# Seven block products instead of eight in the MLP up projections, in a phase of their own

## The chip, the cores and the metric

The kernel runs on one core of a Trainium2 chip. The core has TensorE (matmuls, PE in the profile, their weight loads PEld), VectorE (DVE), ScalarE (ACT), GpSimd (POOL) and SyncE (SP, which here only issues DMAs). The metric is the device time of one execution in microseconds, the median of the runs shown.

## The reference

One inference step of a decoder trunk of two layers, in fp32. The activation x has 1024 features and 1056 tokens (1024 of a prompt, 32 of eight sampled sequences). Each layer has a mixer with an output projection, and an MLP; the change touches the MLP alone.

```python
D_MODEL = 1024
D_FF = 4 * D_MODEL
...
        x = x + mix.astype(dt)
        h = rmsnorm(x, p['norm_mlp'][layer])
        x = x + (jnp.square(jax.nn.relu(h @ p['mlp_up'][layer])) @ p['mlp_down'][layer]).astype(dt)
```

## The kernel before

Everything lies feature by token: x is 8 tiles (KC) of 128 features by T = 1056 tokens. A product works on NT = 3 strips of TC = 352 tokens, one PSUM bank each. Full precision is made of fp32r parts: each operand is split into a high part (the value rounded to fp32r) and a low part (what is left), and each product is three matmuls, w_hi by h_hi, w_hi by h_lo and w_lo by h_hi. The weight tiles (128 outputs by 1024 inputs, 512 KB) come through one buffer, w_raw, and GpSimd splits them, high and low part in an instruction each (L232, L234).

The hidden features of the MLP are 32 tiles. They are taken in pairs: an up pair computes two tiles over 8 k tiles and 3 strips (L696), VectorE takes max(., 0) times the row's rstd out of PSUM (L788), ScalarE squares it and rounds it to the high part (L758, L748), VectorE makes the low part (L776), and a down group multiplies these two tiles with their part of the down weights (L718) and adds 24 chunks (8 feature tiles by 3 strips) to x (L803). Up pairs and down groups alternate: the up products of pair g + 1 are computed before the down products of pair g, so a group's u has a whole stage to be made. A loop runs over the body; head and tail are written out. Six PSUM banks go round (RING).

The norm ahead of the MLP is the class Ahead. Its operand is x times the gain; the row's rstd comes later, at L788. While the output projection adds its last results to x, ScalarE and VectorE make high and low parts of each feature tile as soon as it is whole, and sum the squares (L554); after 72 matmuls of the head TensorE adds these sums over the partitions (L581), ScalarE takes the root (L531, L534).

Of the kernel before, what the change touches and what calls it, by code (L numbers as in the profile page):

```python
# [486 lines left out]
class Ahead:  # L487


    def __init__(self, K, name, gain, out, act):  # L490
# [8 lines left out]
    def act(self, act):
# [3 lines left out]
        def square(k, c):  # L503
            m = NT * k + c
            if k == 0:
                dst = self.acc[:, c]
            else:
                dst = self.sq[:, m % 2]
                if m >= NT + 2:
                    act.wait_ge(*at(f"dve.{n}.acc{m - 2}"))  # L510
            act.activation(dst, K.x[:, k, c * TC:(c + 1) * TC], ACT.Square).then_inc(s.sem, s.step(f"act.{n}.sq{m}"))

        for k in range(KC - 1):
            act.wait_ge(*at(f"dve.{self.out}.add{k}.{NT - 1}"))
            act.activation(self.hi[:, k], K.x[:, k], ACT.Copy, scale=K.column(self.gain, k))\
                .then_inc(s.sem, s.step(f"act.{n}.hi{k}"))
            if k < KC - 3:
                for c in range(NT):
                    square(k, c)
        k = KC - 1  # L520
        for c in range(NT):
            cols = slice(c * TC, (c + 1) * TC)
            act.wait_ge(*at(f"dve.{self.out}.add{k}.{c}"))
            act.activation(self.hi[:, k, cols], K.x[:, k, cols], ACT.Copy, scale=K.column(self.gain, k))\
                .then_inc(s.sem, s.step(f"act.{n}.hi{k}.{c}"))
        for k in (KC - 3, KC - 2, KC - 1):
            for c in range(NT):
                square(k, c)
        for c in range(NT):
            act.wait_ge(*at(f"pe.{n}.sum{c}"))  # L530
            act.activation(self.rstd[:, c], K.psum[:, 6 + c % 2, 0:TC], ACT.Ln, bias=K.derived[:, 0:1], scale=1.0 / D)\  # L531
                .then_inc(s.sem, s.step(f"act.{n}.ln{c}"))
            act.wait_ge(*at(f"act.{n}.ln{c}"))
            act.activation(self.rstd[:, c], self.rstd[:, c], ACT.Exp, scale=-0.5).then_inc(s.sem, s.step(f"act.{n}.rms{c}"))  # L534
# [3481 lines left out]
```

## Time and profile before

| | |
|---|---|
| timed runs | 3446.45, 3441.04, 3446.22 us |
| median | 3446.22 us |
| profiled execution, first to last instruction | 3447.1 us |
| TensorE busy, weight loads busy | 3318.1 us (96%), 3153.9 us (91%) |
| VectorE, GpSimd, ScalarE busy | 1829.4 us (53%), 999.0 us (29%), 828.4 us (24%) |
| matmuls | 30180 |

The page gives no other time for the profiled execution than its span, which is 0.9 us over the median. The busy time of TensorE counts overlapping matmuls once and says little of how dense they are: the distance from one start to the next does. The MLPs lie at about 1286 to 2031 us and 2694 us to the end.

### The profile page before, as it was taken

What the parts mean: (1) busy time and instruction counts of PE and PEld (TensorE: products, weight loads), DVE (VectorE), ACT (ScalarE), POOL (GpSimd) and SP (SyncE); (2) the same over time, 40 slices, a digit from 0 to 9 for tenths busy, and PEclk for the clock granted to TensorE, in tenths of its full rate; (3) what the DMA queues carried; (4) which work ended last, traced back from release to release, by engine and by line L of the source; (5) the groups of instructions that cost most, each with busy time, mean ns of one, the idle gap of its engine ahead of it and who ended that gap; (6) DMA issues with size and microseconds to landing.
All of it is one profiled execution on the core that took longest, in us unless ns stands there. A gap on an engine that the chain in (4) does not pass through costs nothing.

```text
span 3447.1 us, 74524 instructions
## 1 busy us (share of the span) xinstructions
PE 3318.1 (96%) x30180; PEld 3153.9 (91%) x30180; DVE 1829.4 (53%) x2984; ACT 828.4 (24%) x1751; POOL 999.0 (29%) x448
## 2 busy tenths in 40 slices
PE   7999889999999999999999989999999999999998
PEld 6998768888887899999999989999989999999998
DVE  5113864665666564444444474565556644444446
ACT  3344133333233222111111142222212211111112
POOL 3322210110013044333344423222212443333332
PEclk9999899999999999999999999999999999999999
DMA  5113630010012011111111111211231111111111
GB/s 167 57 62 99 192 114 12 23 35 15 24 35 85 27 53 50 49 43 43 49 49 49 43 37 50 70 57 60 73 125 35 56 49 43 43 49 43 43 49 69
DMA packets 81982, 200.20 MB, mean 58 GB/s; under 512 B 9225, under 2 KB 42677, under 8 KB 81625
## 3 DMA queue, kind: packets, MB, share of 16 engines
q1 hardware_dynamic: 37360, 121.39, 10.6%
q10 hardware_dynamic: 44392, 75.42, 6.4%
q8 instruction: 186, 3.05, 0.4%
q14 instruction: 44, 0.35, 0.0%
HBM read 166.57 MB, written 32.57 MB: 58 GB/s over the span
## 4 chain that ended last, share of the span: by engine, by line
PE 80%; DVE 5%; issue 1%; DMA 1%; ACT 1%; ACTq 0%; POOL 0%; DVEq 0%
PE psum L696 21%; PE psum L247 21%; PE psum L718 20%; PE psum L2117 2%; PE psum L3131 2%; PE psum L2134 1%; PE psum L1905 1%; PE psum L2091 1%; PE psum L2171 1%; PE psum L2104 1%; PE psum L2033 1%; PE psum L2137 1%; DVE s_sc L1571 1%; DMA act_lo<-c_lo 1%; DVE c_ks L3373 0%
## 5 line engine op out<-in xcount | busy, mean ns | idle before, releaser
L232 POOL TENSOR_TENSOR w_hi<-w_raw,derived 128x1024 fp32r<-128x1024 f32 x215 | 422.5, 1965 | 2284.0 <-PE psum L247 1327.3
L247 PE MATMUL psum<-act_hi,w_hi 128*128 128x352 f32 x2088 | 704.1, 337 | 28.8 <-DVE act_lo L342 12.1
L247 PE MATMUL psum<-act_hi,w_lo 128*128 128x352 f32 x2088 | 677.4, 324 | 0.0
L247 PE MATMUL psum<-act_lo,w_hi 128*128 128x352 f32 x2088 | 676.7, 324 | 0.0
L234 POOL TENSOR_TENSOR w_lo<-w_raw,w_hi 128x1024 fp32r<-128x1024 f32 x215 | 544.1, 2531 | 16.9
L803 DVE TENSOR_TENSOR x<-x,psum 128x352 f32<-128x352 f32 x768 | 387.3, 520 | 245.2 <-PE psum L718 240.6
L718 PE MATMUL psum<-ff_u_hi,w_hi 128*128 128x352 f32 x1536 | 496.6, 323 | 0.0
L696 PE MATMUL psum<-act_hi,w_hi 128*128 128x352 f32 x1536 | 495.9, 323 | 0.0
L718 PE MATMUL psum<-ff_u_lo,w_hi 128*128 128x352 f32 x1536 | 495.0, 322 | 0.0
L718 PE MATMUL psum<-ff_u_hi,w_lo 128*128 128x352 f32 x1536 | 494.8, 322 | 0.0
L696 PE MATMUL psum<-act_lo,w_hi 128*128 128x352 f32 x1536 | 492.3, 321 | 0.0
L696 PE MATMUL psum<-act_hi,w_lo 128*128 128x352 f32 x1536 | 492.0, 320 | 0.0
L247 PEld LDWEIGHTS psum<-act_hi,w_hi 128*128 128x128 f32 x2088 | 397.0, 190 | 57.8 <-issue 14.9
L247 PEld LDWEIGHTS psum<-act_lo,w_hi 128*128 128x128 f32 x2088 | 398.4, 191 | 2.2
L247 PEld LDWEIGHTS psum<-act_hi,w_lo 128*128 128x128 f32 x2088 | 397.9, 191 | 0.0
L758 ACT ACTIVATE ff_u<-ff_r 128x352 f32<-128x352 f32 x192 | 95.8, 499 | 1141.3 <-DVE ff_r L788 1141.1
L788 DVE SCALAR_TENSOR_TENSOR ff_r<-psum,nf_rstd 128x352 f32<-128x352 f32 x192 | 100.7, 525 | 475.2 <-PE psum L696 468.9
L718 PEld LDWEIGHTS psum<-ff_u_hi,w_lo 128*128 128x128 f32 x1536 | 289.5, 188 | 0.0
L718 PEld LDWEIGHTS psum<-ff_u_lo,w_hi 128*128 128x128 f32 x1536 | 289.1, 188 | 0.4
L718 PEld LDWEIGHTS psum<-ff_u_hi,w_hi 128*128 128x128 f32 x1536 | 289.0, 188 | 0.4
L696 PEld LDWEIGHTS psum<-act_lo,w_hi 128*128 128x128 f32 x1536 | 288.6, 188 | 0.2
L696 PEld LDWEIGHTS psum<-act_hi,w_hi 128*128 128x128 f32 x1536 | 288.1, 188 | 0.2
(470 smaller groups left out, 4440.3 us busy)
## 6 DMA issues: line engine op xcount, KB each, us to landing
w_raw<-weights SPq DMA_DIRECT2D x215, 512.0 KB, 3.3
s_cache<-cache_a ACTq DMA_DIRECT2D x32, 512.0 KB, 6.9
kv<-a_qkv ACTq DMA_DIRECT2D x12, 528.0 KB, 2.7
x<-x_in ACTq DMA_DIRECT2D x8, 528.0 KB, 5.1
y<-end_y SPq DMA_DIRECT2D x12, 352.0 KB, 2.4
c_S_s<-state_c ACTq DMA_DIRECT2D x8, 512.0 KB, 3.5
s_c<-c_S_s ACTq DMA_DIRECT2D x8, 512.0 KB, 2.7
out_raw<-mix ACTq DMA_DIRECT2D x7, 528.0 KB, 7.5
```

The lines of the kernel that those rows point to most:

```text
L232: pool.tensor_tensor(hi, raw, self.zeros, ALU.add).then_inc(s.sem, s.step())
L234: pool.tensor_tensor(lo, raw, hi.bitcast(F32), ALU.subtract).then_inc(s.sem, s.step())
L247: last = pe.matmul(out, w[:, k, :], h[:, k, cols], start=(start and k == ks[0] and m == 0), stop=(stop and k == ks[-1] and m == 2))
L696: last = pe.matmul(out, w[j][:, k, :], h[:, k, cols], start=(k == 0 and t == 0), stop=(k == KC - 1 and t == 2))
L718: last = pe.matmul(out, w[j][:, k, :], u[:, 2 * g + j, cols], start=(j == 0 and q == 0), stop=(j == 1 and q == 2))
L758: act.activation(self.u[:, m % 2], self.r[:, m % 2], ACT.Square)\
L788: dve.scalar_tensor_tensor(out=self.r[:, m % 2], in0=K.psum[:, (chunk + m) % self.RING, 0:TC], scalar=0.0, in1=self.norm.rstd[:, c], op0=A ...
L803: dve.tensor_tensor(K.x[:, k, cols], K.x[:, k, cols], K.psum[:, (chunk + t) % self.RING, 0:TC], ALU.add)\
L1571: dve.tensor_reduce(self.sc[:, g, 16 * q:16 * q + 16], self.prod[:, g].rearrange("p t (h x) -> p (t h) x", h=HEADS_A), AX.X, ALU.add)\
L1905: pe.matmul(ps[:, B.of(f"{i}.{name}{c}"), 0:TC], K.half_ones[:, :], src[:, c * TC:(c + 1) * TC], start=True, stop=True).then_inc(s.sem, s. ...
L2117: last = pe.matmul(ps[other, B.of(f"{i}.T{m}_{G}e{e}"), j * 64:j * 64 + 64], self.L[r, e, j], self.YX[r, e, 0, j], start=True, stop=True)
L3131: last = pe.matmul(ps[64 * half:64 * half + 64, bank, 64 * b:64 * b + 64], k[:, t], q[:, t], start=True, stop=True)
```

## The change

An up pair (two tiles of hidden features, now 0 to 15 of `PAIRS`, in the code w) is seen as a product of 2 x 2 blocks: its weights are split by tile (two) and by inputs (two halves of 512), the activation by inputs (two halves) and by tokens (two halves of 528). The eight block products are replaced by seven of sums and differences of blocks (Winograd's form of Strassen's scheme). P1 and P2 use blocks as they are; P6, P7, P5 use sums of weights S2, S3, S1 and of activations T2, T3, T1; P3 uses S4, P4 uses T4. Each product has 4 k tiles, three terms and two token strips of HC = 264 columns; the strips are taken in turn for every weight tile, in two neighbouring banks. Before, a pair was 2 tiles by 3 strips by 8 k tiles by three terms.

Three products (1, 2, 7) start banks, four add onto them: P6, P5 and P3 onto the banks of P1, P4 onto those of P7. ScalarE copies the state in between out of PSUM (a after P1, b after P6, c after P5), and VectorE makes the four results: 11 from P2 and a, 22 from P7 and c, 12 from P3's bank, 21 from P4's bank and b, each with max and rstd. ScalarE squares into a stage, and SP stores the pair's u to DRAM.

The weight sums S1 to S4 are made by VectorE, the high parts of all seven weight blocks by ScalarE, the low parts by GpSimd, for the next pair while one is computed. The activation sums T1 to T4 are made once per layer, at the end of the output projection and behind it. The MLP's weights are a tensor of their own with two buffers (raw0, raw1), the up pairs come first, then the 16 down groups; these load u from DRAM, split it on ScalarE and VectorE, and multiply as before. Everything is written out, without a loop.

```diff
+    BLOCK = {1: 2, 2: 5, 6: 1, 7: 4, 5: 0, 3: 3, 4: 6}
+    BANK = {1: 0, 6: 0, 5: 0, 3: 0, 2: 2, 7: 4, 4: 4}
+    FRESH = (1, 2, 7)
...
+        def product(w, p):
+            hi, lo = self.block[p]
+            pe.wait_ge(*at(f"split.{n}.{w}.lo{p}"))
+            for tp in range(2):
+                if w == 0:
+                    self.operand_ready(pe, p, tp)
+                if p in self.FRESH:
+                    bank = self.BANK[p] + tp
+                    label = f"dve.{n}.{w - 1}.{ {1: 'r12', 2: 'q11', 7: 'q21'}[p] }" if w else self.emptied(bank)
+                elif p == 4:
+                    label = f"dve.{n}.{w}.q22"
+                else:
+                    label = f"act.{n}.{w}.{ {6: 'a', 5: 'b', 3: 'c'}[p] }{tp}"
+                pe.wait_ge(*at(label))
...
+            for k in range(4):
+                for t, (weight, h) in enumerate(((hi, self.high(p, k)), (hi, self.low(p, k)), (lo, self.high(p, k)))):
+                    for tp in range(2):
+                        out = K.psum[:, self.BANK[p] + tp, 0:HC]
+                        last[tp] = pe.matmul(out, weight[:, k], h[:, tp], start=(p in self.FRESH and k == 0 and t == 0),
+                                             stop=(k == 3 and t == 2), skip_group_check=True)
...
+        for w in range(self.PAIRS):
+            for p in (1, 2, 6):
+                product(w, p)
+            if w == 0:
+                self.pe_sum(pe)
+            for p in (7, 5, 3, 4):
+                product(w, p)
...
+    def operand_ready(self, pe, p, tp):
+        at, n = self.K.plan.at, self.n
+        pe.wait_ge(*at(f"dve.{n}.{ {1: 'lo3', 2: 'lo7', 6: 'lo_T2_3', 7: 'lo_T3_3', 5: 'lo_T1_3', 3: 'lo_B22_3', 4: f'lo_T4_{tp}'}[p] }"))
...
+        if m == 1:
...
+            dve.wait_ge(K.sem(f"{n}_raw1"), 16 * (w + 1))
+            dst, one, two, op = self.sums[0][:, :], a21, a22, ALU.add
+        elif m == 2:
+            dve.wait_ge(K.sem(f"{n}_raw0"), 16 * (w + 1))
...
+            dst, one, two, op = self.sums[1][:, :], self.sums[0][:, :], a11, ALU.subtract
+        elif m == 3:
+            self.block_free(dve, w, 7)
+            dst, one, two, op = self.weight(w, 7), a11, a21, ALU.subtract
...
+    def weight_low(self, pool, w, p):
...
+        pool.wait_ge(*at(f"act.{n}.{w}.hi{p}"))
+        pool.tensor_tensor(lo, self.weight(w, p), hi.bitcast(F32), ALU.subtract).then_inc(s.sem, s.step(f"split.{n}.{w}.lo{p}"))
...
+        for w in range(1, self.PAIRS - 1):
+            keep_both(w, 0)
+            for p in (1, 2):
+                self.weight_high(act, w + 1, p)
+            self.square_out(act, w, "11")
+            keep_both(w, 1)
+            for p in (6, 7):
+                self.weight_high(act, w + 1, p)
+            keep_both(w, 2)
+            self.weight_high(act, w + 1, 5)
+            self.square_out(act, w, "22")
+            self.square_out(act, w, "12")
+            for p in (3, 4):
+                self.weight_high(act, w + 1, p)
+            self.square_out(act, w, "21")
...
+        self.quadrant(dve, 0, "11")
+        for tp in range(2):
+            dve.wait_ge(*at(f"act.{n}.hi_T4_{tp}"))
+            lo = self.far[:, :, 2, 1, tp]
+            dve.tensor_tensor(lo, self.far_full[:, :, 2, 1, tp], self.far[:, :, 2, 0, tp].bitcast(F32), ALU.subtract)\
+                .then_inc(s.sem, s.step(f"dve.{n}.lo_T4_{tp}"))
+        for w in range(self.PAIRS - 1):
+            if w:
+                self.quadrant(dve, w, "11")
+            for m in (1, 2, 3):
+                self.weight_sum(dve, w + 1, m)
+            self.quadrant(dve, w, "22")
+            self.quadrant(dve, w, "12")
+            self.weight_sum(dve, w + 1, 4)
+            self.quadrant(dve, w, "21")
...
```

`weight_high` is ScalarE's rounding of a weight block; for 7 it waits for S3 and, through `block_free`, as S3 does, for P7 of the pair before. `keep_both` with 0, 1, 2 is the copy of a, b, c, two instructions of 264 columns. `quadrant` is VectorE's pass over two banks (two passes where a kept copy is added), `square_out` ScalarE's square into the stage.

Three places of the program show the order that results. ScalarE, one pair in the middle of the up phase; before, where a pair is two operations in turn:

```order
L758 ACTIVATE ff0_u_176<-ff0_r_175 128x352 [waits dve_done]
L748 ACTIVATE ff0_u_hi_173<-ff0_u_176 128x352 [waits act_done]
```

and now (w1 to w7 are the weight blocks of the next pair, a, b, c the copies out of PSUM, stage the squares):

```order
L905 ACTIVATE ff0_a_177<-psum 128x264 [waits dve_done,pe_done] x2
L697 ACTIVATE ff0_w1_hi_187<-ff0_raw0_184 128x512 [waits pe_done,ff0_raw0]
L697 ACTIVATE ff0_w2_hi_189<-ff0_raw0_184 128x512 [waits pe_done,ff0_raw0]
L915 ACTIVATE ff0_stage_176<-ff0_r_180 128x2x264 [waits ff0_u_stored0,dve_done]
L905 ACTIVATE ff0_b_178<-psum 128x264 [waits dve_done,pe_done] x2
L697 ACTIVATE ff0_w6_hi_191<-ff0_s2_182 128x512 [waits pe_done,dve_done]
L697 ACTIVATE ff0_w7_hi_193<-ff0_w7_full_201 128x512 [waits pe_done,dve_done]
L905 ACTIVATE ff0_c_179<-psum 128x264 [waits dve_done,pe_done] x2
L697 ACTIVATE ff0_w5_hi_195<-ff0_s1_181 128x512 [waits pe_done,dve_done]
L915 ACTIVATE ff0_stage_176<-ff0_r_180 128x2x264 [waits ff0_u_stored1,dve_done]
```

The copies of c, for which TensorE waits ahead of P3, stand behind the rounding of w7, which waits for TensorE and VectorE.

VectorE, where the projection ends and the MLP begins; before (x is the projection's last adds, act_lo the low parts, nf_acc the sum of squares, ff_r the first result):

```order
L3522 TENSOR_TENSOR x<-x,psum 128x352 [waits pe_done]
L542 SCALAR_TENSOR_TENSOR act_lo<-x,vec,act_hi 128x352 [waits act_done]
L3522 TENSOR_TENSOR x<-x,psum 128x352 [waits pe_done]
L542 SCALAR_TENSOR_TENSOR act_lo<-x,vec,act_hi 128x352 [waits act_done] x2
L554 TENSOR_TENSOR nf_acc<-nf_acc,nf_sq 128x352 [waits dve_done,act_done] x9
L788 SCALAR_TENSOR_TENSOR ff_r<-psum,nf_rstd 128x352 [waits act_done,pe_done] x2
```

and now, from the low part of B22 on to the result 22 of the first pair, ahead of which P4 can't start (far holds the operands of P3, P5 and P4, s_ and w_full the weight sums of the second pair):

```order
L1065 SCALAR_TENSOR_TENSOR ff_far<-x,vec,ff_far 128x528 [waits act_done] x4
L1071 SCALAR_TENSOR_TENSOR ff_far<-ff_far_full,vec,ff_far 128x528 [waits act_done] x4
L1074 SCALAR_TENSOR_TENSOR ff_far_full<-x,vec,ff_near 128x528 x4
L1080 TENSOR_TENSOR ff_far_full<-ff_far_full,ff_near 128x4x264 [waits dve_done]
L1080 TENSOR_TENSOR ff_far_full<-ff_far_full,ff_near 128x4x264
L1094 TENSOR_TENSOR ff_r<-psum,ff_a 128x528 [waits act_done,pe_done]
L1099 SCALAR_TENSOR_TENSOR ff_r<-ff_r,ff_rstd 128x528 [waits act_done,dve_done]
L1118 TENSOR_TENSOR ff_far<-ff_far_full,ff_far 128x4x264 [waits act_done] x2
L684 TENSOR_TENSOR ff_s_181<-ff_raw_185 128x512 [waits ff0_raw1,split_done]
L684 TENSOR_TENSOR ff_s_182<-ff_s_181,ff_raw_184 128x512 [waits split_done,dve_done,ff0_raw0]
L684 TENSOR_TENSOR ff_w_full<-ff_raw_184,ff_raw_185 128x512 [waits pe_done]
L1094 TENSOR_TENSOR ff_r<-psum,ff_c 128x528 [waits act_done,pe_done]
```

The passes over the operand that stood one by one behind each row's adds now stand in a row behind the last one.

VectorE, where the up products end and the down groups begin; before, the last up pair and the adds of the group behind it (of the pair before):

```order
L788 SCALAR_TENSOR_TENSOR ff_r<-psum,nf_rstd 128x352 [waits act_done,pe_done]
L776 TENSOR_TENSOR ff_u_lo<-ff_u,ff_u_hi 128x352 [waits act_done] x2
L803 TENSOR_TENSOR x<-x,psum 128x352 [waits dve_done,pe_done]
L803 TENSOR_TENSOR x<-x,psum 128x352 [waits pe_done] x23
```

and now (ff_u_0_lo and ff_u_1_lo are the low parts of the first group's u, loaded from DRAM, ff_b the result 21 of the last pair):

```order
L1099 SCALAR_TENSOR_TENSOR ff_r<-psum,ff_rstd 128x528 [waits act_done,pe_done]
L1108 TENSOR_TENSOR ff_u_0_lo<-ff_u_raw_207,ff_u_0_hi 128x1056 [waits act_done]
L1108 TENSOR_TENSOR ff_u_1_lo<-ff_u_raw_208,ff_u_1_hi 128x1056 [waits act_done]
L1094 TENSOR_TENSOR ff_r<-psum,ff_b 128x528 [waits act_done,pe_done]
L1099 SCALAR_TENSOR_TENSOR ff_r<-ff_r,ff_rstd 128x528 [waits dve_done]
L1142 TENSOR_TENSOR x<-x,psum 128x352 [waits dve_done,pe_done]
L1142 TENSOR_TENSOR x<-x,psum 128x352 [waits pe_done] x7
```

Both low parts stand behind the result 12, and TensorE's first group waits for both.

## Rows read from the trace of the kernel before

**Rows 1.** The page, chain that ended last: shares by engine, by line.
```profile
PE 80%; DVE 5%; issue 1%; DMA 1%; ACT 1%; ACTq 0%; POOL 0%; DVEq 0%
PE psum L696 21%; PE psum L247 21%; PE psum L718 20%; PE psum L2117 2%; PE psum L3131 2%; PE psum L2134 1%; PE psum L1905 1%; PE psum L2091 1%; PE psum L2171 1%; PE psum L2104 1%; PE psum L2033 1%; PE psum L2137 1%; DVE s_sc L1571 1%; DMA act_lo<-c_lo 1%; DVE c_ks L3373 0%
```
**Rows 2.** The same chain in time, first MLP: start us, us, what.
```profile
1297.45 0.61 PE psum L581 x2
...
1298.08 0.56 ACT nf_rstd L531
...
1299.55 34.36 PE psum L696 x216
1333.90 22.96 PE psum L718 x144
1356.86 22.89 PE psum L696 x144
```
**Rows 3.** TensorE's 256-column matmuls: timeline (start, us, ...), group (busy us, mean ns).
```profile
360.85 0.62 PE L1656 MATMUL psum<-s_q,s_pick 64*128 64x256 f32 x4
...
L1656 PE MATMUL psum<-s_q,s_pick 64*128 64x256 f32 x4 | 0.6, 274 | 0.0
```
**Rows 4.** Weight loads for 64-column matmuls: timeline; one line's durations, min/median/max ns.
```profile
524.22 1.86 PEld L2104 LDWEIGHTS psum<-b_tmv,b_KA 128*128 128x128 f32 x16
...
L2104 PEld LDWEIGHTS psum<-b_tmv,b_KA x192: 186/192/192, 524.2 to 1187.2; 128*128 128x128 f32 x192
```
**Rows 5.** TensorE's timeline around one wait for a ScalarE copy.
```profile
2086.90 0.32 PE L247 MATMUL psum<-act_hi,w_lo 128*128 128x352 f32 x1
2087.87 1.07 PE L3114 MATMUL psum<-ident,c_i 128*128 128x128 f32 x8 [0.65 <-ACT c_gate L3227]
...
2088.80 0.41 PE L247 MATMUL psum<-act_hi,w_hi 128*128 128x352 f32 x1
2089.04 0.32 PE L247 MATMUL psum<-act_lo,w_hi 128*128 128x352 f32 x1
```
**Rows 6.** ScalarE's timeline, same stretch.
```profile
2087.26 0.46 ACT L3227 ACTIVATE c_gate<-psum 128x352 f32<-128x352 f32 x1 [3.35 <-PE psum L247]
...
2088.53 1.09 ACT L3233 ACTIVATE c_v<-psum 128x512 f32<-128x512 f32 x2 [0.81 <-PE psum L3114]
```
**Rows 7.** ScalarE's groups: copies out of PSUM (busy us, mean ns, idle before).
```profile
L1837 ACT ACTIVATE b_raw<-psum 128x352 f32<-128x352 f32 x36 | 16.7, 465 | 97.0 <-PE psum L247 74.5 <-DVE s_sc L1571 10.9 <-DVE s_st L1605 6.0
...
L1221 ACT ACTIVATE a_og<-psum 128x256 f32<-128x256 f32 x24 | 9.1, 381 | 14.2 <-PE psum L1137 13.9
```
**Rows 8.** Groups: GpSimd's weight splits, VectorE's passes, ScalarE's rounding of 1056 columns.
```profile
L232 POOL TENSOR_TENSOR w_hi<-w_raw,derived 128x1024 fp32r<-128x1024 f32 x215 | 422.5, 1965 | 2284.0 <-PE psum L247 1327.3 <-PE psum L718 528.6 <-DMA w_raw<-weights 407.0
L234 POOL TENSOR_TENSOR w_lo<-w_raw,w_hi 128x1024 fp32r<-128x1024 f32 x215 | 544.1, 2531 | 16.9
L803 DVE TENSOR_TENSOR x<-x,psum 128x352 f32<-128x352 f32 x768 | 387.3, 520 | 245.2 <-PE psum L718 240.6
L776 DVE TENSOR_TENSOR ff_u_lo<-ff_u,ff_u_hi 128x352 fp32r<-128x352 f32 x192 | 208.2, 1085 | 34.8 <-ACT ff_u_hi L748 34.7
...
L3390 DVE TENSOR_TENSOR c_o_lo<-c_o,c_o_hi 128x1056 fp32r<-128x1056 f32 x6 | 7.4, 1240 | 0.0
...
L3262 ACT ACTIVATE c_o_hi<-c_o 128x1056 fp32r<-128x1056 f32 x6 | 6.5, 1078 | 0.0
```
**Rows 9.** VectorE's timeline at the head of the second MLP.
```profile
2696.26 6.82 DVE L554 TENSOR_TENSOR nf_acc<-nf_acc,nf_sq 128x352 f32<-128x352 f32 x6
```
**Rows 10.** TensorE's timeline after an idle stretch; then a window (busy us, clock, DMA).
```profile
2011.88 0.86 PE L363 MATMUL psum<-nm_acc,ones 128*128 128x352 f32 x2 [3.54 <-DVE nm_acc L325]
...
2013.34 0.49 PE L718 MATMUL psum<-ff_u_hi,w_hi 128*128 128x352 f32 x1
2013.64 0.49 PE L718 MATMUL psum<-ff_u_lo,w_hi 128*128 128x352 f32 x1
...
2012.70:2016.00 3.30, 3.30 (x14) 3.30 (x13) 0.96 (x2) 1.63 (x4) 0.00 (x0) 0.50 0.39 146
```
**Rows 11.** The page, DMA issues: size, median us to landing.
```profile
w_raw<-weights SPq DMA_DIRECT2D x215, 512.0 KB, 3.3
```

More of the change, by code:

```diff
@@ L140 @@
 FF_TILES = 32
-TILES_MLP, TILES_C = 2 * FF_TILES, 32
+TILES_C = 32
 class Kernel:
@@ L501, in act @@
         s = K.plan.steps["act"]
[L503 to L534, printed above, removed]
@@ L536, in low, with keep_both @@
-    def low(self, dve, k, c=None):
+        def keep_both(w, m):
+            for tp in range(2):
+                self.keep(act, w, m, tp)
+        self.act_rows(act)
+        keep_both(0, 0)
+        for j in range(4):
+            act.wait_ge(*at(f"split.{n}.T1_{j}"))
+            act.activation(self.high(5, j), self.full(5, j), ACT.Copy, scale=self.gain_of(j))\
+                .then_inc(s.sem, s.step(f"act.{n}.hi_T1_{j}"))
+        self.weight_high(act, 0, 5)
+        self.weight_high(act, 0, 3)
@@ new lines, in act @@
+        keep_both(0, 1)
+        self.weight_high(act, 0, 4)
+        self.act_root(act)
+        for tp in range(2):
+            self.keep(act, 0, 2, tp)
+            act.wait_ge(*at(f"dve.{n}.T4_{tp}"))
+            act.activation(self.far[:, :, 2, 0, tp], self.far_full[:, :, 2, 1, tp], ACT.Copy)\
+                .then_inc(s.sem, s.step(f"act.{n}.hi_T4_{tp}"))
+        for p in (1, 2):
+            self.weight_high(act, 1, p)
+        self.square_out(act, 0, "11")
+        for p in (6, 7, 5):
+            self.weight_high(act, 1, p)
@@ new lines, in lower, with low_row @@
+        def lower(p, j, name):
+            lo = self.low(p, j)
+            dve.tensor_tensor(lo, self.full(p, j), self.high(p, j).bitcast(F32), ALU.subtract)\
+                .then_inc(s.sem, s.step(f"dve.{n}.lo_{name}_{j}"))
+        def low_row(k):
+            p, j = (1 if k < 4 else 2), k % 4
+            dve.scalar_tensor_tensor(out=self.low(p, j), in0=self.tokens(k, 0), scalar=self.gain_of(k),
+                                     in1=self.high(p, j).bitcast(F32), op0=ALU.mult, op1=ALU.subtract)\
+                .then_inc(s.sem, s.step(f"dve.{n}.lo{k}"))
@@ new lines, in add @@
+        def add(k):
+            dve.wait_ge(*at(f"act.{n}.sq{k}"))
+            if k > 1:
+                dve.wait_ge(*at(f"dve.{n}.acc{k - 1}"))
+            src = self.sq_last if k == KC - 1 else self.sq
+            dve.tensor_tensor(self.rstd[:, :], self.rstd[:, :], src[:, :], ALU.add).then_inc(s.sem, s.step(f"dve.{n}.acc{k}"))
+        if k and c == 0:
+            dve.wait_ge(*at(f"act.{n}.hi{k - 1}"))
+            low_row(k - 1)
+            if k > 1:
+                add(k - 1)
+        if k >= 5 and c == 1:
+            for p, name in ((6, "T2"), (7, "T3")):
+                dve.wait_ge(*at(f"act.{n}.hi_{name}_{k - 5}"))
+                lower(p, k - 5, name)
```

782 lines of the change are left out of this document (483 added, 299 removed).

## The prediction

> **What bounds the kernel now.** I read the chain that ended last first: four fifths of the span is TensorE, and the two lines of the MLP, the up products and the down products, carry a fifth of the span each [rows 1]. The same chain in order of time shows how: up pairs of 22.89 us and down groups of 22.96 us follow one another with nothing between them, 144 matmuls each, so 0.159 us a matmul; the only break is at the head of an MLP, where the sums of the norm hold TensorE for 2.1 us (1297.45 to 1299.55) [rows 2]. So the MLP stages are worth exactly what TensorE's list of matmuls is worth, as long as nobody else is late. 32 up pairs (16 in each of two layers) make 732 us.
>
> **Pace of the new products.** A pair had 144 matmuls of 352 columns; it now has 7 products x 4 tiles x 3 terms x 2 strips = 168 of 264 columns. 7/8 of the columns, but 24 more instructions, so the cost that a matmul has beside its columns decides. The trace has one stream of short fp32r matmuls at the full clock (256 columns at 1.2 GHz alone would be 0.213 us): four of 256 columns take 0.62 us of which the last one's length is 0.274, so (0.62 - 0.274)/3 = 0.115 us each [rows 3]. Rounded ends leave 0.114 to 0.117; I take 0.116. Between 256 and 352 columns that is 0.159 - 0.116 = 0.043 us for 96 columns, so 264 columns are 0.116 + 8 x 0.043/96 = 0.120 us, and a pair of 168 is 20.16 us, 2.73 us less than before. The bound below is the weight load that each matmul carries: sixteen of them behind each other take (1.86 - 0.19)/15 = 0.111 us, and that stream cannot go faster even with 64 columns to compute [rows 4]. The bound above is 0.122, which is 0.159 less 88 columns at 2.4 GHz, as if the whole rest belonged to the instruction. That is -48 us and +11 us over 5376 matmuls.
>
> **The wait added in every pair.** P6, P5 and P3 are added onto the banks of P1, and before each of them ScalarE must have copied the state so far away (a, b, c). For a and b another product runs meanwhile (P2, P7: 24 x 0.120 = 2.88 us). For c none does: P5 and P3 follow each other on TensorE and P3 waits for both strips of c. The trace shows what one such turn costs: last matmul 2086.90, copy 2087.26 for 0.46 us, next matmul 2087.87, 0.97 us from start to start [rows 5, 6]. With two copies: from the last matmul of strip 0, 0.36 us less 0.04 for the 88 columns fewer, 0.28 us until the second copy starts (two of 512 columns take 1.09 us, so 0.50 apart; 248 columns fewer at (465 - 381)/96 = 0.9 ns each), 0.39 us for that copy, 0.15 us back to TensorE: 1.14 us, where 0.24 us would have passed anyway; and the first matmul after a wait is followed 0.08 us late (2088.80 to 2089.04 against 0.159) [rows 5 to 7]. That is 1.0 us a pair. Below it is 0.8 us, the single copy as measured; above it depends on ScalarE being free.
>
> It should be. In its list the weight split for P7 of the next pair stands ahead of the two copies of c, and waits for a sum that VectorE makes (S3) only when P7 is done. P7 ends 2.88 us before P5. A sum of 512 columns takes 0.68 us when VectorE has the memory to itself (0.52 us for 352, 1.24 for 1056), up to twice that beside GpSimd (1085 ns against 520 ns for 352 columns), and the split 0.6 us: 0.2 + 0.7 to 1.4 + 0.6 = 1.5 to 2.2 us [rows 8]. At least 0.7 us is left. S1 and S2 must come earlier; they wait for a tile of 512 KB that is fetched in 3.3 us once GpSimd has finished with the old one, about 3 us into the pair, so at about 6.5 us, where VectorE has the two passes behind P2 (which ends at 5.8 us) until 7.5 to 8.5 us anyway [rows 11].
>
> The engines have room: GpSimd 7 splits of half 2531 ns, 8.9 us in a pair of 21.2; ScalarE 6 copies, 7 splits and 4 squares, some 9 us; VectorE 4 sums and 7 passes over 528 columns, 8 us alone and 13 beside GpSimd [rows 7, 8].
>
> So a pair is 20.16 + 1.0 = 21.16 us, 1.73 us less than 22.89, and 32 pairs give **-55 us**.
>
> **The start of the phase.** Before, the operand was ready 352 columns at a time, and the head cost 2.1 us. Now P4 of the first pair needs nearly all of VectorE's list behind the last add of the projection: 2 passes of 264 columns, 15 of 528 (low parts of the last row, T2, T3, B22 and T1, and a first step of T4), 4 weight sums, 5 of 1056 (the norm's sum, T4 and its low part) and 3 of 528 for the results of P2 and P7, by the same two points 2 x 0.43 + 18 x 0.70 + 4 x 0.68 + 5 x 1.24 = 22.4 us. GpSimd's 4 differences and 3 splits in that time (some 9 us) hold VectorE up by at most their own length; how that looks is seen in the sums of the old norm, six of 352 columns in 6.82 us instead of 3.1 [rows 9]. From 1 us after the projection's end that is P4 at 23.4 to 32.4 us, where a later pair has it at 6 x 2.88 + 1.0 = 18.3 us. Less the 2.1 us saved: 3.0 to 12.0 us a layer. I take 7.5, the middle, since the ends are the same list with and without sharing: **+15 us**.
>
> **The turn from up to down.** Before, u went straight into the next group and no turn existed. Now it goes through DRAM, and the first down group needs the last sums first: behind P3 of the last pair come VectorE's pass (0.2 + 0.7), the square (0.65), two copies of 1056 columns to fp32r (1.08 and 1.0) and the low part of the second (1.24): 4.9 us and some 0.3 us for the hand-overs, of which P4 covers 2.9. That is 2.3 us if GpSimd is silent. It isn't: it splits the weights of the second group just then, instructions of 2.0 and 2.5 us, and both low parts can be caught by one: up to 6.8 us [rows 8]. I take 5. After an idle stretch of 3.54 us the trace has TensorE at a granted clock of 0.50, the 1.2 GHz level, for the next 3.3 us, 0.29 us a matmul, 12 of them, so 1.6 us lost [rows 10]. 6.6 us a layer, **+13 us**.
>
> **What I cost at nothing.** The down groups keep their 144 matmuls of 352 columns and 22.96 us. VectorE has 24 adds of 0.52 us and two low parts of 1.24 to 3.8 us there, 15 to 20 us of 22.96; the six banks of 0.957 us each, less the 0.9 us of a drain and an add, cover a delay of 4.8 us. If that cover is gone, each microsecond a group is 30 us. The stores and loads of u (528 KB each) and the weight fetches have a pair or a group of time each, where a fetch of 512 KB takes 3.3 us [rows 11]; one that is late is the second rival.
>
> **Sum.** 3447.1 - 55 + 15 + 13 = 3420 us by the span of the profiled execution, which is 0.9 us over the median of the runs shown, 3446.2; I give **3420**. Its own range is 3399 to 3440.
>
> The Trainium skill (TensorE: Matmul & The Clock Gate, Back-to-back issue gap) has for an isolated warm matmul N/2.4 + 2.5 ns, so 112.5 ns at 264 columns; by it a pair would be an estimated 18.9 us and the sum some 40 us lower. The trace speaks against it: the same rule gives 149 ns at 352 columns and 109 at 256, where the rows have 159 and 116.
>
> **Rivals.**
> *The pace falls to the weight load.* If what exceeds the columns at 352 comes from something else than the matmul, 264 columns could run at the 0.111 us of rows 4: 168 x 0.111 = 18.65 us, 48 us less in all, 3372 us. The 256-column rows at 0.116 speak against it, as they already have a weight load each. 6 in 100. By its rule above the Trainium skill (TensorE: Matmul & The Clock Gate, Back-to-back issue gap) stands on this side.
> *The copy of c is late (slower).* If S1 to S3 slip because the tile lands late or GpSimd holds VectorE, ScalarE's split for P7 blocks the copy of c, and P3 waits for that. From about 0.7 us of slip on it costs its full length 32 times. At 1.5 us beyond the slack: +48 us, 3468 us. For it: VectorE's doubled times in rows 8 and 9, and four engines in one chain. Against: 2 us of spare time for S1 and S2, 0.7 us at least for S3. Slip beyond the slack of 0.85 us a pair takes the whole gain of 27 us. 10 in 100.
> *Start and turn cost twice as much.* Lists blocked throughout: +28 us, 3448 us. 8 in 100.
> *The columns don't matter.* If a matmul kept 0.159 us, a pair would be 26.7 + 1.0 us and the kernel some 180 us slower, over 3600 us. The 256-column rows exclude it nearly. 2 in 100.
>
> **How the numbers follow.** My forecast holds 74 in 100 (70 faster, 4 within 0.2%). The range of 3396 to 3452 takes in its own range, the bounds of start and turn, and the doubled start; it leaves out the late copy, the weight-load pace and the unchanged pace, 18 in 100. By 0.2%, 7 us and about what a measurement of this kernel can tell from no change: faster 70 + 6 + 2 = 78, within 4 + 4 = 8, slower 10 + 2 + 2 = 14.
>
> **What would show it.** Right: up matmuls 0.120 us apart; one idle stretch of TensorE in each pair, between P5 and P3, some 0.8 us idle with a c copy as its end; a pair every 21.2 us; down groups at 22.96 us; a first pair of some 31 us; 5 us of idle time ahead of the first down group, ended by VectorE, and a clock of 0.50 behind it. Wrong: waits at P1, P6, P7 or P4 of later pairs, a c copy that starts later than 0.1 us after P5, waits in the down groups, or another pace.

## The result and the profile after

The changed kernel takes 3435.4 us (median of 12 runs, 3428.02 to 3443.05), the kernel before 3446.34 us in 12 runs beside it: a ratio of 0.997 with a 95% interval of 0.996 to 0.998. It is faster, by 11 us. The forecast was 26 us faster. 3435.4 lies in the range given, but 15 us of the gain are missing, and the terms of the sum must show where. The profiled execution has a span of 3434.0 us, 13.1 less than the one before.

A view of the page first: busy time, share and instructions of each engine.

```profile
PE 3264.2 (95%) x30948; PEld 3092.5 (90%) x30948; DVE 1963.8 (57%) x3052; ACT 998.2 (29%) x1989; POOL 1054.0 (31%) x552
```

TensorE has 768 matmuls more, 24 for each of the 32 pairs, and is busy 54 us less. The span fell by only a quarter of that, so TensorE now waits, and the stages must tell where. The chain of waits in order of time (start, length, what) answers to [rows 2]:

```profile
1311.92 1.67 DVE ff_s L684
1315.81 20.19 PE psum L772 x144
1336.72 20.72 PE psum L772 x168
1358.16 20.72 PE psum L772 x168
...
1636.88 3.16 PE psum L772 x24
1643.63 1.26 DVE ff_u_lo L1108
1645.14 349.20 PE psum L805 x2178
```

Three things are to be seen. The pieces of 168 matmuls come every 21.44 us (1336.72 to 1358.16), with a hole of 0.72 us between them. Ahead of the first one the chain is on VectorE (a weight sum). Between the last up product and the first down matmul it is on VectorE again. These are the three waits that the prediction priced.

**The steady pair.** TensorE's and ScalarE's timeline at the turn from P5 to P3 (idle time in brackets):

```profile
1335.58 0.40 PE L772 MATMUL psum<-ff_far,ff_w_lo 128*128 128x264 f32 x2
1336.72 0.49 PE L772 MATMUL psum<-ff_far,ff_w_hi 128*128 128x264 f32 x2 [0.73 <-ACT ff_c L905]
...
1335.90 0.67 ACT L905 ACTIVATE ff_c<-psum 128x264 f32<-128x264 f32 x2 [1.42 <-PE psum L772]
```

P5's last two matmuls start at 1335.58 and 1335.70; ScalarE copies both strips of c in 0.67 us, and P3 starts at 1336.72: a step of 1.02 us where a matmul's is 0.12, 0.89 us lost, and the second matmul of P3 follows 0.20 us behind the first, another 0.08. All 30 later pairs show the same, and none has another wait. A product without a wait takes 2.93 us from start to start, so a matmul 0.122 us.

**The first pair** of layer 0 runs from 1284.16 to 1321.22, 37.06 us, of layer 1 from 2687.50 to 2725.20, 37.70 us. TensorE's waits in the first one:

```profile
1289.53 0.73 PE L772 MATMUL psum<-ff_near,ff_w_hi 128*128 128x264 f32 x4 [2.29 <-DVE ff_near L1024]
...
1307.50 1.18 PE L772 MATMUL psum<-ff_far,ff_w_hi 128*128 128x264 f32 x4 [2.05 <-ACT ff_c L905]
1315.81 1.22 PE L772 MATMUL psum<-ff_far,ff_w_hi 128*128 128x264 f32 x4 [3.61 <-DVE ff_r L1094]
```

P2, P3 and P4 wait (and P7, behind the norm's sums). Four matmuls of 264 columns take 0.65 us in later pairs; the first four of P3 and P4 take 1.2. Windows show why: the column before the last two is the granted clock.

```profile
1315.80:1321.20 5.40, 5.39 (x24) 5.40 (x25) 3.31 (x3) 2.28 (x4) 4.11 (x4) 0.50 0.24 91
2720.60:2725.20 4.60, 4.53 (x25) 4.56 (x25) 3.38 (x3) 2.12 (x4) 3.61 (x3) 0.63 0.09 36
1645.20:1648.60 3.40, 3.40 (x13) 3.40 (x14) 1.53 (x3) 0.64 (x1) 0.00 (x0) 0.54 0.26 106
```

The first two are P4 of the two first pairs, the third is the start of the down groups in layer 0: TensorE is at the 1.2 GHz level behind its waits. VectorE's and GpSimd's timelines in that first pair:

```profile
1287.47 1.80 DVE L1024 SCALAR_TENSOR_TENSOR ff_near<-x,vec,ff_near 128x528 fp32r<-128x528 f32 x1
1293.35 2.80 DVE L1065 SCALAR_TENSOR_TENSOR ff_far<-x,vec,ff_far 128x528 fp32r<-128x528 f32 x4
1296.07 5.88 DVE L1071 SCALAR_TENSOR_TENSOR ff_far<-ff_far_full,vec,ff_far 128x528 fp32r<-128x528 f32 x4
1311.84 1.75 DVE L684 TENSOR_TENSOR ff_s<-ff_raw 128x512 f32<-128x512 f32 x1
1314.89 0.70 DVE L1094 TENSOR_TENSOR ff_r<-psum,ff_c 128x528 f32<-128x528 f32 x1
...
1284.40 6.07 POOL L737 TENSOR_TENSOR ff_far_full<-x 128x528 f32<-128x528 f32 x4 [1.41 <-PE psum L247]
1295.44 1.85 POOL L705 TENSOR_TENSOR ff_w_lo<-ff_s,ff_w_hi 128x512 fp32r<-128x512 f32 x1 [4.97 <-ACT ff_w_hi L697]
1297.26 1.73 POOL L705 TENSOR_TENSOR ff_w_lo<-ff_w_full,ff_w_hi 128x512 fp32r<-128x512 f32 x1
```

Four passes of 528 columns take 2.80 us when GpSimd is silent and 5.88 us beside its splits; one takes 1.80 beside the differences (T1). The 29 instructions from 1285.03 to the sum of P7 and c (1314.89 to 1315.59) that P4 waits for would be 22.4 us by the prediction's lengths and take 30.6. VectorE has no gap to speak of between them.

In layer 1 the same 29 instructions take less time and begin later. TensorE's first matmuls of the MLP there, GpSimd's differences, VectorE's last add of the projection, and the first and the last line of the list:

```profile
2687.50 0.64 PE L772 MATMUL psum<-ff_near,ff_w_hi 128*128 128x264 f32 x4
2687.74 6.00 POOL L737 TENSOR_TENSOR ff_far_full<-x 128x528 f32<-128x528 f32 x4 [0.45 <-PE psum L247]
2693.06 0.52 DVE L3816 TENSOR_TENSOR x<-x,psum 128x352 f32<-128x352 f32 x1
2693.68 0.49 DVE L1010 SCALAR_TENSOR_TENSOR ff_near_full<-x,vec,ff_side 128x264 f32<-128x264 f32 x1
2719.77 0.69 DVE L1094 TENSOR_TENSOR ff_r<-psum,ff_c 128x528 f32<-128x528 f32 x1
```

VectorE makes the projection's last add 5.6 us behind TensorE's first matmul, where it was 0.25 us in layer 0. So the list begins 6.2 us behind that matmul instead of 0.9, and it takes 26.8 us instead of 30.6.

**The turn** of layer 0, on VectorE, ScalarE and TensorE:

```profile
1642.45 2.43 DVE L1108 TENSOR_TENSOR ff_u_lo<-ff_u_raw,ff_u_hi 128x1056 fp32r<-128x1056 f32 x2 [1.69 <-ACT ff_u_hi L929]
...
1641.35 2.04 ACT L929 ACTIVATE ff_u_hi<-ff_u_raw 128x1056 fp32r<-128x1056 f32 x2
...
1645.14 0.40 PE L805 MATMUL psum<-ff_u_hi,w_hi 128*128 128x352 f32 x1 [2.18 <-DVE ff_u_lo L1108]
...
1634.11 2.39 POOL L728 TENSOR_TENSOR w_lo<-ff_raw,w_hi 128x1024 fp32r<-128x1024 f32 x1
```

The order is the one forecast: square, two roundings, two low parts, then the first down matmul. The GpSimd line is its last one before the turn: it was done at 1636.50 and did nothing more until the down groups ran. All other down groups keep 22.96 us.

Here is the sum again, both layers, forecast beside trace (pairs: 32 x (21.44 - 22.89); start: first pairs less 21.44 and less the 2.1 us of before; turn: the steps of 2.46 and 2.49 us less 0.12, and first down groups of 24.72 and 23.13 instead of 22.96 us):

| term | forecast | trace |
|---|---|---|
| 32 pairs | -55 | -46.5 |
| two starts | +15 | +27.7 (13.5 and 14.2) |
| two turns | +13 | +6.6 (4.1 and 2.5) |
| elsewhere | 0 | -0.9 |
| span | -27 | -13.1 |

### The profile page after: what moved, and what is told of

Its sections match the earlier page's. It is cut to its first block, busy times and chain, and to the rows that moved or that the text cites. A ratio compares the mean times of both kernels' runs of the same rounds, so it can differ in the third digit from the quotient of the medians.

```text
span 3434.0 us, 71544 instructions
## 1 busy us (share of the span) xinstructions
PE 3264.2 (95%) x30948; PEld 3092.5 (90%) x30948; DVE 1963.8 (57%) x3052; ACT 998.2 (29%) x1989; POOL 1054.0 (31%) x552
## 4 chain that ended last, share of the span: by engine, by line
PE 55%; DVE 4%; issue 1%; ACT 1%; DMA 1%; ACTq 0%; DVEq 0%
PE psum L805 20%; PE psum L772 19%; PE psum L247 11%; PE psum L3426 2%; DMA act_lo<-c_lo 1%; DVE c_ks L3668 0%; PE psum L3471 0%; PE psum L3482 0%; PE psum L3464 0%; PE psum L3481 0%; PE psum L3409 0%; DVE nm_acc L325 0%; ACT ff_c L905 0%; DVE psum L3813 0%; DVE x L1142 0%
## 5 line engine op out<-in xcount | busy, mean ns | idle before, releaser
L247 PE MATMUL psum<-act_hi,w_hi 128*128 128x352 f32 x2088 | 704.8, 338 | 25.6 <-DVE act_lo L342 12.2
L247 PE MATMUL psum<-act_hi,w_lo 128*128 128x352 f32 x2088 | 677.4, 324 | 0.0
L247 PE MATMUL psum<-act_lo,w_hi 128*128 128x352 f32 x2088 | 676.8, 324 | 0.0
L232 POOL TENSOR_TENSOR w_hi<-w_raw,derived 128x1024 fp32r<-128x1024 f32 x87 | 173.7, 1996 | 1430.9 <-PE psum L247 1315.1
L247 PEld LDWEIGHTS psum<-act_hi,w_hi 128*128 128x128 f32 x2088 | 397.5, 190 | 53.9 <-issue 15.6
L247 PEld LDWEIGHTS psum<-act_lo,w_hi 128*128 128x128 f32 x2088 | 398.8, 191 | 2.4 <-issue 0.2
L772 PE MATMUL psum<-ff_near,ff_w_hi 128*128 128x264 f32 x2048 | 336.6, 287 | 7.3 <-DVE ff_near L1024 7.3
L772 PEld LDWEIGHTS psum<-ff_near,ff_w_hi 128*128 128x128 f32 x2048 | 287.5, 190 | 8.1 <-issue 5.2
L772 PE MATMUL psum<-ff_far,ff_w_hi 128*128 128x264 f32 x1536 | 256.2, 289 | 33.1 <-ACT ff_c L905 25.7
L234 POOL TENSOR_TENSOR w_lo<-w_raw,w_hi 128x1024 fp32r<-128x1024 f32 x87 | 223.3, 2567 | 6.8
```

The lines of the kernel that those rows point to most:

```text
L232: pool.tensor_tensor(hi, raw, self.zeros, ALU.add).then_inc(s.sem, s.step())
L234: pool.tensor_tensor(lo, raw, hi.bitcast(F32), ALU.subtract).then_inc(s.sem, s.step())
L247: last = pe.matmul(out, w[:, k, :], h[:, k, cols], start=(start and k == ks[0] and m == 0), stop=(stop and k == ks[-1] and m == 2))
L772: last[tp] = pe.matmul(out, weight[:, k], h[:, tp], start=(p in self.FRESH and k == 0 and t == 0), stop=(k == 3 and t == 2), skip_group_ch ...
```

## The experiments

Each kernel is the changed one with the edit shown; ratios are to the kernel before, run beside it (its medians lay between 3443.7 and 3450.0 us, so ratios compare better than times).

**Strips one after the other.** The changed kernel takes the two strips of a product in turn, so both end with the last two matmuls.

```diff
-            for k in range(4): ... for tp in range(2): last[tp] = pe.matmul(...)
-            for tp in range(2): last[tp].then_inc(...)
+            for tp in range(2):       # waits of strip tp, then
+                for k in range(4): ... last = pe.matmul(...)
+                last.then_inc(...)
```

> The two strips of a product one after the other: all 12 matmuls of strip 0, then the 12 of strip 1, each strip with its own waits. Theory (the stall is two copies that both gate P3): P3 now needs only the first strip's copy of c, which has the 12 matmuls of strip 1 of P5 (12 x 0.122 = 1.46 us) as cover for its 0.8 us, and the second copy is covered by strip 0 of P3. The 1.016 us step ahead of P3 goes back to 0.122, pairs 2 to 16 go from 21.44 to about 20.52 us, and 31 pairs give 28 us: about 3407 us. Rival (the weights that stay for two matmuls make the short pace): with a new weight tile for every matmul the pace of 0.122 rises, up to the 0.159 of the 352-column matmuls; at 0.128 the gain is gone, at 0.159 a pair takes 26.7 us. Rival 2 (the copies contend with TensorE for the banks, not only for the order): the step shrinks but part of it stays, 0.3 us or more, 21 us or less gained.

3408.53 us, ratio 0.988 (0.986 to 0.990) against 0.997. ScalarE's and TensorE's timeline at the same turn:

```profile
1361.11 0.37 ACT L902 ACTIVATE ff_c<-psum 128x264 f32<-128x264 f32 x1
1362.56 0.39 ACT L902 ACTIVATE ff_c<-psum 128x264 f32<-128x264 f32 x1 [1.08 <-PE psum L770]
...
1362.24 0.28 PE L770 MATMUL psum<-ff_far,ff_w_lo 128*128 128x264 f32 x1
1362.36 0.41 PE L770 MATMUL psum<-ff_far,ff_w_hi 128*128 128x264 f32 x2
...
1347.80:1368.30 20.50, 20.50 (x170) 20.50 (x169) 9.01 (x11) 8.86 (x17) 9.93 (x8) 1.00 0.32 105
```

The first copy runs under P5's second strip, the second under P3's first; P3 follows P5 at 0.12 us, and in the window of one pair TensorE is busy throughout. Pairs take 20.49 us; the first ones, 36.93 and 37.83, are what they were. The theory holds to 0.03 us a pair, and the pace is the same 0.122 us with a new weight tile for every matmul: taking the strips in turn bought nothing and cost 0.95 us in each pair.

**What a short matmul costs.** Fewer of a strip's columns are multiplied, so the result is incomplete; one run each.

```diff
-  out = K.psum[:, bank + tp, 0:HC];  pe.matmul(out, weight[:, k], h[:, tp], ...)
+  out = K.psum[:, bank + tp, 0:e];   pe.matmul(out, weight[:, k], h[:, tp, 0:e], ...)
```

> The matmuls of the up products leave out columns of each strip: 224 of the 264 are computed in layer 0, 176 in layer 1; copies and passes stay at 264. Measures what a matmul costs by its columns. Theory (columns at 2.4 GHz plus 12 ns, which 0.159 at 352 and 0.122 at 264 both give): 0.1057 us in layer 0 and 0.0857 in layer 1, steady pairs of about 18.7 and 15.3 us if other engines keep up. Rival (each matmul carries a weight load of 0.111 us): 0.111 us in both layers, 19.6 us pairs in both. My forecast's line (0.045 us per 100 columns from 0.120): 0.102 and 0.081.

> The matmuls of the up products leave out columns of each strip: 256 of the 264 are computed in layer 0, 240 in layer 1; copies and passes stay at 264. Theory (the larger of the columns at 2.4 GHz plus 12 ns, and of the 0.112 that 224 columns took): 0.119 us at 256 and 0.112 at 240, steady pairs of 20.9 and 19.7 us. Rival (the four matmuls of 256 columns in the kernel before were typical): 0.115 to 0.116 us at 256, 20.4 us a pair.

A product of 24 takes 2.85 us at 256 columns, 2.70 at 240 and 2.68 at 224: 0.119, 0.112 and 0.112 us a matmul (the run cols2 took 3395.71 us). Down to 240 columns the time follows the columns, at 224 it stays; the sum of columns and 12 ns misses 224 columns (0.106). The time there is near the pace of the weight loads in [rows 4], 0.111, which makes these the likely floor. At 256 columns the stream takes 0.119, not the 0.115 of the four matmuls of [rows 3]; those had weights of 64 rows and not of 128, and whether that or their small number makes the difference is not shown. Layer 1 with 176 columns was a surprise, and it made the run slower than any other (3639.98 us). Windows of one pair with 224 and with 176 columns, and the weight loads of both (mean ns of one):

```profile
1340.00:1359.70 19.70, 18.96 (x170) 18.80 (x169) 9.95 (x11) 8.81 (x18) 9.98 (x7) 1.00 0.33 110
2700.00:2736.70 36.70, 36.06 (x170) 35.86 (x169) 9.48 (x11) 8.71 (x18) 11.29 (x8) 0.50 0.21 72
...
L773 PEld LDWEIGHTS psum<-ff_near,ff_w_hi 128*128 128x128 f32 x860 | 113.3, 192 | 0.0
...
L773 PEld LDWEIGHTS psum<-ff_near,ff_w_hi 128*128 128x128 f32 x960 | 233.5, 333 | 0.0
```

The clock fell to 0.50 in the first pair, as in the changed kernel, but here it stayed there for the 15 pairs behind it; a matmul took 0.213 us, with 333 ns for a weight load instead of 192. So 176 columns say nothing of the full clock.

**The first pair: which list?** Three edits, each for the first pair alone.

```diff
 # q22, VectorE                           # cfirst, ScalarE
+quadrant(0, "22")                        -keep(c0); hi(T4_0); keep(c1); hi(T4_1)
 weight_sum(1, S1..S3)                    +keep(c0); keep(c1); hi(T4_0); hi(T4_1)
-quadrant(0, "22")
 # listfix: quadrant(0, "22") and quadrant(0, "12") ahead of S1..S3 on VectorE,
 #          square "22" ahead of the second pair's high parts of P6, P7, P5 on ScalarE
```

> In the first pair alone, ScalarE makes both copies of c one after the other, before it takes up the high part of T4, instead of waiting for T4's first strip between them. Theory (VectorE's list sets the first pair): P3 starts 1.3 us earlier in layer 0 (step of 1.0 instead of 2.3 us) and runs faster, but P4 still waits for the sum of P7 and c behind S3 on VectorE: first pairs within 0.5 us of 37.06 and 37.70, no change of time (3435). Rival (ScalarE's order sets the first pair, as c is the last that both P3 and P4 need): first pairs 1.3 to 2.5 us shorter, 3431 us.

> In the first pair alone, VectorE adds P7 and c (which P4 waits for) ahead of the weight sums S1 to S3 of the second pair instead of behind them. Theory (VectorE's list sets the first pair): P4 of the first pair, 31.7 and 33.2 us behind the first matmul of its layer now, comes about 3 us earlier (the three sums' 1.75 + 0.69 + 0.68 in layer 0, 1.78 + 1.58 + 0.68 in layer 1), the idle stretch ahead of it shrinks from 3.9 to 0.9 us in layer 0, and P4 then also runs at the full clock: 24 matmuls at 0.122 instead of 0.220, 2.4 us in layer 0, 1.6 in layer 1. First pairs of 31.6 to 34 and 32 to 35 us, 6 to 11 us in all: 3425 to 3429 us. Rival (the sums are wanted just as early): the second pair then waits at P6, P7 or P5 for its split weights and gives the gain back; a second pair over 21.44 us and a total within 3 us of 3435.

> The run q22 moved the wait: P4 of the first pair came 3 us earlier and P1 of the second pair then waited 2.6 us for its banks, which VectorE frees only behind S1 to S3. Here both results, of P7 and of P3, stand ahead of S1 to S3 in the first pair (and ScalarE squares the first of them ahead of the high parts that need these sums). Theory (VectorE's list sets the first pair, and what counts is only what must come before P4 and before the second pair): first pair of 31 to 32 us in layer 0, 32 to 33.5 in layer 1, second pair 21.4; 5 us a layer less than the changed kernel, 3425 us. Rival (the sums are only pushed on, to P6, P7 or P5 of the second pair): second pair 23 us or more, total 3430 or above.

With the copies of c together P3 came at a later pair's step of 1.02 us, and P4 waited so much longer (idle 6.43 us): first pairs of 37.01 and 37.44 us, 3434.09 us, ratio 0.996 (0.995 to 0.997), no change. With P7's result ahead of the sums the first pairs were 34.11 and 35.70 us, but the second ones 22.91 and 23.0: 3433.18 us, ratio 0.996 (0.994 to 0.997), hardly a gain. The gain was given back, though at P1 and not at P6, P7 or P5 as the rival had it. TensorE, VectorE and ScalarE there:

```profile
1312.52 0.72 PE L772 MATMUL psum<-ff_far,ff_w_hi 128*128 128x264 f32 x4 [0.56 <-DVE ff_r L1094]
1318.04 1.22 PE L772 MATMUL psum<-ff_near,ff_w_hi 128*128 128x264 f32 x4 [2.39 <-POOL ff_w_lo L705]
...
1317.19 0.71 DVE L1099 SCALAR_TENSOR_TENSOR ff_r<-psum,ff_rstd 128x528 f32<-128x528 f32 x1 [1.82 <-ACT ff_stage L915]
...
1316.46 0.63 ACT L915 ACTIVATE ff_stage<-ff_r 128x528 f32<-128x528 f32 x1
```

The profile puts P1's wait down to GpSimd, but VectorE's pass on P3's result, which frees P1's banks, ends at 1317.90, 0.14 us before P1; that split is of P7's weights, which P1 doesn't need. P1 then runs at half the clock, 1.22 us for its first four matmuls. VectorE's pass had waited for a square that ScalarE made only behind the high parts of S1 to S3: the list crosses two engines. Listfix moves both, and the first pairs are 31.55 and 32.59 us, P4 at the full clock; the second pairs take 22.0 and 22.53 us, a small wait at P6. 3423.71 us, ratio 0.994 (0.992 to 0.996), as the theory had it but for the second pairs; the first two pairs together are 4.9 and 4.0 us shorter than in the changed kernel. So the order of VectorE's list, with what hangs on it, sets the start.

**The sharing with GpSimd.** The four differences are made by VectorE.

```diff
-pool.tensor_tensor(full(5, j), tokens(j, 1), tokens(j, 0), subtract)   # GpSimd, j = 0..3
+dve.tensor_tensor(full(5, j), tokens(j, 1), tokens(j, 0), subtract)    # VectorE, behind T3 and T2
```

> T1, the four differences that GpSimd makes at the start of the phase (1.4 to 1.8 us each, beside VectorE's list), is made by VectorE instead, behind T3 and T2 of the last rows. Theory (an instruction of GpSimd beside VectorE holds it up by about its own length, so that GpSimd's T1 costs VectorE's list 3 to 4 us): VectorE gets four instructions of 0.7 us more and loses that sharing; its instructions at the start of the phase run at 0.5 to 0.76 us instead of 1.0 to 1.87, and P4 of the first pair starts within 1 us of now (31.7 and 33.2 us behind the first matmul), P2 of layer 1 2 us earlier or more. Rival (the doubled lengths have another cause, or GpSimd's work is free): P4 starts 2.8 us later, about 34.5 and 36 us.

```profile
1286.38 2.56 DVE L1054 TENSOR_TENSOR ff_far_full<-x 128x528 f32<-128x528 f32 x4
1288.85 0.76 DVE L1020 SCALAR_TENSOR_TENSOR ff_near<-x,vec,ff_near 128x528 fp32r<-128x528 f32 x1
1295.26 2.80 DVE L1071 SCALAR_TENSOR_TENSOR ff_far<-ff_far_full,vec,ff_far 128x528 fp32r<-128x528 f32 x4
...
1294.36 7.57 POOL L705 TENSOR_TENSOR ff_w_lo<-ff_s,ff_w_hi 128x512 fp32r<-128x512 f32 x1 [10.96 <-ACT ff_w_hi L697]
```

VectorE does 2.56 us more, the pass of 1.80 us takes 0.76, and P4 starts 1.8 and 0.3 us earlier (29.8 and 32.9 us behind the first matmul), in layer 0 better than the theory had it. So T1 on GpSimd, 6 us of work, had cost VectorE an estimated 4.4 us (2.56 + 1.8) in layer 0 and 2.9 in layer 1. In layer 1 it had done so ahead of the list: this now begins 3.0 us behind the first matmul and not 6.2. P2 came 0.7 us earlier there and not 2. The second effect wasn't expected: now GpSimd was held up, its first split lasted 7.57 us while VectorE ran at full length. The time was 3433.97 us, one run.

**The turn.** The first group's u was stored 300 us before; only the lists hold it back.

```diff
 # ScalarE, last pair                        # VectorE, last pair
+u_high(0, 0..1)                              +u_low(0, 0..1)
 square("22"); square("12")                   quadrant("12")
-u_high(0, 0..1)                              -u_low(0, 0..1)
```

> At the turn, ScalarE's and VectorE's high and low parts of the first group's u (stored 300 us before, loaded since P6 of the last pair) stand ahead of the results of P3 and P4 instead of between them. Theory (only the order of the lists makes the turn's wait, no data is late): the first down matmul follows P4 of the last pair without a wait, step of under 0.5 us instead of 2.46 and 2.49, last pairs of 21.5 us instead of 23.8, and the first down group at 22.96 to 23.1 us in both layers (24.72 in layer 0 now, where TensorE ran at the 1.2 GHz level): 4.1 and 2.5 us less, 3429 us. Rival (u's load or the first group's weights are what is late): the step stays above 2 us with a DMA or GpSimd as its end.

```profile
1642.77 0.40 PE L772 MATMUL psum<-ff_far,ff_w_lo 128*128 128x264 f32 x2
1643.01 0.32 PE L805 MATMUL psum<-ff_u_hi,w_hi 128*128 128x352 f32 x1
```

The first down matmul follows the last up matmul at once, and both first down groups take 23.05 us. The wait was the order of two lists, as the trace shows. The time, 3430.11 us, fits the 3429 of the theory, but single runs of a kernel differ by more than this gain.

**Together.**

> The strips one after the other, both copies of c together, both results ahead of the sums in the first pair, and the first group's u early at the turn. If the terms are separate, their gains add: 28 of the strips, 10 of the first pairs, 6 of the turn from 3435.4: 3391 us, steady pairs of 20.49 us, ratio to the kernel before 0.983. If the strips take the cover away that the lists had in the first pairs or at the turn (shorter pairs, same lists), 3395 to 3400 us.

> As the run best, but ScalarE takes T4's first strip between the two copies of c again in the first pair. In the run best TensorE ran P4 of the first pairs at the 1.2 GHz level behind a step of 4.83 us (layer 0); in the run listfix, with the two copies apart, the waits stood before P3 and P4 by turns and P4 ran at the full clock. Theory (one long wait ahead of P4 lowers the clock, two short ones do not): first pairs of 31.5 and 32.6 us instead of 33.71 and 33.95, 3.5 us less, 3390 us. Rival (with the strips one after the other P3's first strip starts early anyway): first pairs within 0.5 us of the run best, 3394.

> As the run best2, with T1 made by VectorE instead of GpSimd. By the run t1dve (P4 of the first pair 1.8 and 0.3 us earlier) some 2 us less than best2, 3388 us, if VectorE's list still sets the first pair; rival (the list is as long with its own four instructions as with the sharing): the same time as best2.

| run | us | ratio (interval) | first pairs |
|---|---|---|---|
| best | 3393.98 | 0.985 (0.983 to 0.988) | 33.71, 33.95 |
| best2 | 3394.55 | 0.985 (0.984 to 0.987) | 31.47, 34.63 |
| best2_t1 | 3385.85 | 0.983 (0.981 to 0.985) | 31.16, 33.08 |

Best came within 3 us of the sum of the gains, which is less than its runs differ among each other. In its trace the clock took some of the gain back: P4 of the first pairs came as early as in listfix (28.5 and 29.4 us behind the first matmul) but took 5.2 and 4.5 us where it should take 2.9. Best2 missed its theory: by its first two pairs layer 0 gained 0.9 us, with P4 at the full clock and a wait in the second pair, and layer 1 lost 1.0, with P4 at half of it; the time is the same. Windows of these two P4 (span; PE busy, granted clock, DMA share, GB/s):

```profile
1317.20:1320.30 3.10, 3.03 (x25) 1.00 0.00 0
2695.30:2700.80 5.50, 5.45 (x25) 0.50 0.00 0
```

Best2_t1 has the lowest time of the study, 58 us below the kernel before where the change alone is 11, though the intervals of these three overlap; by the traces its first two pairs are 1.6 and 1.9 us shorter than best2's.

## Why the prediction was right or wrong

- **Which waits there would be: right.** One stall a pair between P5 and P3 ended by the copy of c, a start set by VectorE's list, a turn, down groups at 22.96 us. No copy was late, and the rivals of a late copy, of the weight-load pace and of unchanged columns didn't come.
- **Pace of the new products: mis-sized, some 10 us.** The step drew a line through 0.159 at 352 columns and 0.116 at 256, the second from four matmuls. The stream takes 0.122 us, which was the upper bound of the step (88 columns at 2.4 GHz less than 0.159). 5376 x 0.002 us. The run cols2 shows which point was off: 0.119 at 256 columns. By the estimate from the Trainium skill (TensorE: Matmul & The Clock Gate, Back-to-back issue gap: N/2.4 + 2.5 ns for an isolated warm matmul) 264 columns would be 112.5 ns; the trace has 122.
- **The stall at P3: right.** From the last matmul of strip 0 to P3 the step had 1.14 us, and the trace has 1.14 (1335.58 to 1336.72). 1.0 us a pair was forecast; 0.97 are in the trace (0.89 and 0.08), and 0.95 went with the stall in the run strips. That it can be had for nothing by taking the strips one after the other was not seen.
- **The start: the term that failed.** The step let VectorE's list begin 1 us behind the projection's end and took the middle, 26.9 us, between the list alone (22.4) and the list with all of GpSimd's work on it (31.4); P4 would come at 27.9 us, and it came at 31.7 and 33.2. In layer 0 the begin was right and the list took 30.6 us: nearly all of GpSimd's work fell on it. In layer 1 the list took the middle, 26.8 us, but began 6.2 us behind the first matmul, a delay for which the step had no term: VectorE still had passes and adds of the projection to make, and 3.2 us of the delay went in the run t1dve, so they hang on GpSimd's differences. The Trainium skill has a rule for this (SBUF — State Buffer, SBUF: two separate sides): of a VectorE instruction with two SBUF inputs and a GpSimd instruction that reads SBUF, whichever starts first gets the shared ports for the whole instruction and blocks the other. The traces agree with it: 5.88 us against 2.80 for the same four passes, and in the run t1dve GpSimd was held up for 7.57 us instead. Secondly, the step left out the clock: P4 itself ran at the 1.2 GHz level and took 2.5 and 1.6 us longer, a price the prediction put on the turn alone. Of the 12.7 us missed, some 4 are the clock, 4 the longer list of layer 0 and 5 the late begin in layer 1. The rival of a doubled start and turn came in its first half: 27.7 us against 15 for the start, but 6.6 against 13 for the turn.
- **The turn: mis-sized the other way, 6 us.** 5 us of idle time were forecast, between 2.3 with GpSimd silent and 6.8; it was silent, and the step was 2.46 us. Behind it the clock cost 1.76 us in layer 0, as forecast, and 0.17 in layer 1.
- In sum +8.5, +12.7 and -6.4 us, and -0.9 elsewhere: 14 us. The single largest part is the start.

Open is why the clock falls in one first pair and not in another. P4 behind a step of 3.75 us ran at the full clock (best2, layer 0) and behind one of 2.98 us at half of it (best2, layer 1); the length of the last wait alone doesn't decide. Best2's layer 0 had a second step, of 1.09 us within P3, but the changed kernel's layer 0 had two as well, 2.33 us ahead of P3 and 3.90 ahead of P4, and ran P4 at half the clock.

## What to carry to other kernels

Where a product's result must leave PSUM before the next one may be added onto it, finish one half of it early: the copy of that half lies under the other half's matmuls, and the order cost nothing here. A head that runs once per layer takes as long as the longest list of one engine with all its blocking counted, from the moment that this engine is done with the stage before. The middle between a list alone and a list with sharing is no safe estimate: one layer took the shared end here, the other began its list late. Count also what TensorE's clock does after the wait. Moving one instruction up a full list moves the wait; only what leaves the list, or goes behind the point where the next stage needs it, shortens it.

## What the runs showed of the hardware

- fp32r matmuls in a stream at the full clock: 0.159 us at 352 columns, 0.122 at 264, 0.119 at 256, 0.112 at 240 and 0.112 at 224. The fall ends at the pace that sixteen weight loads behind each other have in [rows 4], 0.111 us.
- With 176 columns TensorE stayed at the granted clock of 0.50 for 15 pairs, over 550 us, although it was busy 36.06 of 36.70 us in each; with 224 columns it was back at 1.00 early in the second pair. In the next stage, of 352 columns, it was back at 1.00 within the first down group.
- VectorE and GpSimd hold each other up, not always the same one: four of VectorE's passes took 5.88 us instead of 2.80 in layer 0 of the changed kernel, while one GpSimd split grew from 1.85 to 7.57 us in the run t1dve.
